# A layer norm's centring moved to GpSimd, and VectorE's convolution taps put in another order

## The chip, the core and the metric

The kernel runs on one core of a Trainium2 chip. A core has five engines with queues of their own: TensorE (PE) multiplies matrices, VectorE (DVE) and ScalarE (ACT) work on rows of elements, GpSimd (POOL) does so too and issues some DMAs, SyncE (SP) here issues the weight DMAs. Engines wait for each other by semaphores alone. The metric is the device time of one execution in microseconds (us); smaller is better. Three runs of the kernel before took 3524.65, 3524.81 and 3528.46 us.

## The reference

All is float32. A first block (mLSTM and a gated spatial unit) takes x of 512 tokens by 2048 features to a new x. The second block puts 16 meta tokens in front (528 tokens in all), applies a layer norm, and then twice this layer:

```python
def _hybrid_layer(h, pos, w_in, ...):
    proj = h @ w_in
    (c_val, c_glu, c_gate, q, k, v, a_gate, r_x, r_gate) = jnp.split(proj, split_pts, axis=-1)
    c = c_val * jax.nn.sigmoid(c_glu)
    c = _causal_depthwise_conv_2(c, conv_dw_w, conv_dw_b)      # 31 taps
    c = jax.nn.silu(_layer_norm(c, conv_ln_g, conv_ln_b))
    y_conv = (c @ conv_pw_w + conv_pw_b) * jax.nn.silu(c_gate)
    ...                                                        # sliding window attention with sinks
    r = _causal_depthwise_conv_2(r_x, lru_conv_w, lru_conv_b)
    r = _rg_lru(r, lru_wa, lru_ba, lru_wx, lru_bx, lru_lambda) # a recurrence over the tokens
    y_lru = r * jax.nn.silu(r_gate)
    mixed = jnp.concatenate([y_conv, y_attn, y_lru], axis=-1) @ w_out
    return _layer_norm(DEEPNORM_ALPHA * h + mixed, ln_post_g, ln_post_b)
```

A layer norm subtracts the mean over the features from each token, multiplies by one over the root of the variance, then by a weight g and adds b. So there are three norms over the full width: the one before the layers (n = 0), the one behind layer one (n = 1) and the one behind layer two (n = 2), whose result is the output.

## The kernel before

Activations lie with features on partitions: a block of 128 features by 528 tokens is one tile row, and 16 blocks (KT) are a full activation. Every large product is done in three passes to keep float32 accuracy: weights and activations are split into a high part (`w_high`, `x_high`, written by ScalarE as a rounding copy) and the rest (`w_low`, `x_low`, written by VectorE as a subtraction). A unit is 16 blocks of the contraction by 256 output features; its weights come in four pieces, and for each piece SyncE's DMA fills `w_raw`, ScalarE does `high(U, j)`, VectorE `low(U, j)`, and TensorE waits for `lo_ready` in `arrive` before it goes through the piece in its first pass (24 matmuls for 128 outputs). Each engine's program is written out by hand in the order in which it runs; nothing reorders it.

**The norms** (`norm` of each engine). The residual lies in `residual` (`res`), its sums were taken along the way. TensorE sums over partitions and ScalarE writes the mean of each token to `norm_mean_bc` (`mub`, semaphore `mu_ok`), VectorE finishes the variance in three operations (L1567, L1569, L1571), TensorE sums again, ScalarE takes the root into `norm_scale_bc` (`lrb`, `ln_rt`, L1059), and VectorE inverts it (L1581). VectorE centres a block (`center`, L1576), six of them ahead (`AHEAD`), and multiplies it by the scale (L1587). ScalarE then writes the block twice, each time with weight and bias: as `y_layer` (L1065) and, in the inner norms n = 0 and 1, rounded as `x_high` (L1068). VectorE subtracts the two into `x_low` (L1595), which TensorE's next unit waits for. Three weight pieces (`low`) are mixed in.

**The attention groups.** A layer has four groups g of four heads. Group g has four units (conv, attention gate, LRU input, and the next group's q), and in their shadow run the attention of its heads, 128 channels of the 31-tap convolution, and 128 channels of the recurrence (LRU). GpSimd does taps 0 to 8 into `y_layer` (`ct`), VectorE the others into `c_partial` (`taps(a0, a1)`, L1689, one operation and one drain each), and adds the two at the end (`c_taken`, L1773). The LRU chain on VectorE waits for `r_act2` from ScalarE (gates, tanh, exp), multiplies three times (L1777 to L1781, `r_w`), waits for ScalarE's root (`r_sqrt`), goes on (L1783), scans over the tokens (L1785) and writes y (L1788, `lru_done`). The next thing in VectorE's loop is `lows(V + 1)`, the four weight pieces of the next group's first unit. Behind the fourth group TensorE sums the convolution's output for its norm (`c_mean`, which waits for `c_taken` of all groups), in the middle of a unit.

Of the kernel before, what the change touches and what calls it, by code (L numbers as in the profile page):

```python
# [21 lines left out]
ACT = mybir.ActivationFunctionType  # L22
# [79 lines left out]
def program(nc, a, out):  # L102
# [14 lines left out]
    with ExitStack() as ctx:  # L117
# [148 lines left out]
        def sem(name):  # L266
# [35 lines left out]
        ln_local, ln_mean, mu_ok, ln_m2, ln_mm, ln_rt, ln_t, y_full = (  # L302
            sem("ln_local"), sem("ln_mean"), sem("mu_ok"), sem("ln_m2"), sem("ln_mm"), sem("ln_rt"), sem("ln_t"), sem("y_full"))
# [91 lines left out]
        def _(pool):  # L395
# [38 lines left out]

            with pool.Fori(0, LAYERS) as l:
                pool.wait_ge(pads_ok, 1)
# [51 lines left out]
                pool.drain()  # L488

# [393 lines left out]
        def _(act):  # L883
# [165 lines left out]
            def norm(n, U=None):  # L1049
# [13 lines left out]
                for d in range(KT):  # L1063
                    act.wait_ge(ln_t, KT * n + d + 1)
                    act.activation(y2[:, d, :], res[:, d, :], ACT.Identity, bias=plc(PL_PB + d), scale=plc(PL_PG + d))\  # L1065
                       .then_inc(y_full, 1)
                    if U is not None:
                        act.activation(xh[:, d, :], res[:, d, :], ACT.Identity, bias=plc(PL_PB + d), scale=plc(PL_PG + d))\  # L1068
                           .then_inc(xh_done, 1)
# [239 lines left out]
        def _(dve):  # L1309
# [241 lines left out]
            def norm(n, U=None):  # L1551
# [22 lines left out]

                def center(d):
                    dve.tensor_tensor(res[:, d, :], res[:, d, :], mub[:], ALU.subtract)  # L1576

                for d in range(AHEAD):
                    center(d)
# [3 lines left out]
                for d in range(KT + 2 if U is not None else KT):  # L1583
                    if d < KT:
                        if d % 4 == 0:
                            dve.drain()
                        dve.tensor_tensor(res[:, d, :], res[:, d, :], lrb[:], ALU.mult).then_inc(ln_t, 1)  # L1587
                        if d + AHEAD < KT:
                            center(d + AHEAD)
# [7 lines left out]
            AHEAD = 6  # L1597
# [11 lines left out]
            with dve.Fori(0, LAYERS) as l:  # L1609
# [35 lines left out]
                with dve.Fori(0, NKV) as g:  # L1645
# [122 lines left out]
                    taps(20, 27)  # L1768
                    attended(1)
                    taps(27, TAPS)  # L1770
                    dve.wait_ge(c_part, G + 1)
                    ct = y2[:, ds(Y_CONV + g, 1), :].squeeze(1)
                    dve.tensor_tensor(ct, ct, cacc[:], ALU.add).then_inc(c_taken, 1)  # L1773

                    dve.wait_ge(r_act2, G + 1)
# [5 lines left out]
                    dve.scalar_tensor_tensor(rth[:], rgx, 1.0, rth[:], ALU.add, ALU.mult).then_inc(r_w, 1)  # L1781
                    dve.wait_ge(r_sqrt, G + 1)
# [118 lines left out]
```

## Time and profile before

| | before |
|---|---|
| runs, us | 3524.65, 3524.81 (median), 3528.46 |
| profiled execution, us | 3524.65, of which span 3522.6 |
| TensorE busy (matmul) | 3354.9 us, 95% |
| VectorE busy | 1702.0 us, 48% |
| ScalarE busy | 1310.0 us, 37% |
| GpSimd busy | 315.4 us, 9% |
| mean granted clock of TensorE | 0.978 |

The shares are averages over the whole run. What a change is worth is seen only where an engine that TensorE waits for is touched. Of the page's 40 slices of 88 us, those of the three norms (about 1,800, 2,640 and 3,480 us) are the ones in which TensorE's digit and its clock fall. In a timeline row the columns are the start and the length in us, the engine, the line, the operation, what it writes and reads, its shape, how many were merged, and in brackets the idle time before it and what ended that. Operations of one engine overlap by a little, so starts are closer than lengths say.

### The profile page before, as it was taken

The page shows a single profiled execution, that of the slowest core. Times are in us where ns is not written, and L with a number is a line of the kernel's source. Part 1 is how long each engine was busy: PE and PEld are TensorE (multiplying, and loading weights), DVE is VectorE, ACT ScalarE, POOL GpSimd, SP SyncE. Part 2 cuts the span into 40 slices and gives each one's busy share as a digit, 9 for nine tenths or more (in the row PEclk, how much of TensorE's full clock was granted, in tenths as well). Part 3 has the DMA queues.
Part 4 walks back from the last instruction along what each step waited for, and adds up shares of the span by engine and source line. Part 5 has one row for each costly group of instructions (what it writes and reads, how often), then busy time and mean ns, then how long its engine had stood idle before and what let it go on. Part 6 is the DMA issues. An engine that isn't in the chain of part 4 may idle for free.

```text
span 3522.6 us, 58033 instructions
## 1 busy us (share of the span) xinstructions
PE 3354.9 (95%) x21518; PEld 3031.3 (86%) x21518; DVE 1702.0 (48%) x2289; ACT 1310.0 (37%) x2069; POOL 315.4 (9%) x320
## 2 busy tenths in 40 slices
PE   6999999999999999899969999999996999999996
PEld 5888988888888888788849999999996999999995
DVE  5332233334443434325683555556545455555555
ACT  3332233233333333323242554545224445545422
POOL 2000000000000000000000331330000214312000
PEclk9999999999999999999979999999997999999997
DMA  5332233233232323322213222223323222221421
GB/s 183 96 90 89 83 95 95 84 95 99 80 101 77 101 77 92 124 95 95 95 54 127 73 74 74 68 72 113 99 72 108 85 74 62 73 73 61 145 95 48
DMA packets 346082, 316.88 MB, mean 90 GB/s; under 512 B 18785, under 2 KB 339321, under 8 KB 344001
## 3 DMA queue, kind: packets, MB, share of 16 engines
q1 hardware_dynamic: 338944, 281.09, 26.2%
q10 hardware_dynamic: 2592, 19.18, 1.4%
q0 software_dynamic: 4400, 14.62, 1.2%
q8 instruction: 98, 1.61, 0.2%
q14 instruction: 48, 0.39, 0.0%
HBM read 297.74 MB, written 17.07 MB: 89 GB/s over the span
## 4 chain that ended last, share of the span: by engine, by line
PE 39%; issue 13%; DVE 3%; ACT 1%; DMA 1%; POOLq 1%; POOL 1%; DVEq 0%; ACTq 0%
PE ps L496 11%; PE ps L497 11%; PE ps L498 11%; PE ps L771 1%; PE ps L730 1%; DMA residual_stream<-y_layer 1%; DVE residual L1576 1%; DVE residual L1587 0%; PE ps L745 0%; PE ps L778 0%; PE ps L802 0%; PE ps L668 0%; PE ps L749 0%; DVE w_low L1314 0%; ACT x_high L1017 0%
## 5 line engine op out<-in xcount | busy, mean ns | idle before, releaser
L496 PE MATMUL ps<-x_high,w_high 128*128 128x264 f32 (+1 forms) x5280 | 1738.3, 329 | 65.9 <-DVE x_low L1595 47.5
L497 PE MATMUL ps<-x_low,w_high 128*128 128x264 f32 (+1 forms) x5280 | 1707.8, 323 | 0.0
L498 PE MATMUL ps<-x_high,w_low 128*128 128x264 f32 (+1 forms) x5280 | 1703.6, 323 | 0.0
L1314 DVE TENSOR_TENSOR w_low<-w_raw,w_high 128x1024 fp32r<-128x1024 f32 x524 | 640.7, 1230 | 1152.1 <-ACT w_high L890 1126.6
L496 PEld LDWEIGHTS ps<-x_high,w_high 128*128 128x128 f32 x5280 | 1000.5, 189 | 155.7 <-DVE x_low L1595 45.9
L497 PEld LDWEIGHTS ps<-x_low,w_high 128*128 128x128 f32 x5280 | 1000.7, 190 | 84.1 <-issue 3.8
L498 PEld LDWEIGHTS ps<-x_high,w_low 128*128 128x128 f32 x5280 | 997.3, 189 | 77.7
L890 ACT ACTIVATE w_high<-w_raw 128x1024 fp32r<-128x1024 f32 x524 | 551.7, 1058 | 730.6 <-PE ps L498 612.4
L502 PE MATMUL ps<-w_high,x_high 128*128 128x256 f32 x1184 | 333.1, 281 | 2.0 <-ACT w_spatial_rowsum L937 2.0
L503 PE MATMUL ps<-w_high,x_low 128*128 128x256 f32 x1184 | 333.1, 281 | 0.0
L504 PE MATMUL ps<-w_low,x_high 128*128 128x256 f32 x1184 | 333.0, 281 | 0.0
L502 PEld LDWEIGHTS ps<-w_high,x_high 128*128 128x128 f32 x1184 | 222.7, 188 | 3.7 <-issue 2.8
L504 PEld LDWEIGHTS ps<-w_low,x_high 128*128 128x128 f32 x1184 | 223.3, 189 | 0.0
L503 PEld LDWEIGHTS ps<-w_high,x_low 128*128 128x128 f32 x1184 | 222.6, 188 | 0.8
L1689 DVE SCALAR_TENSOR_TENSOR c_partial<-c_raw,par,c_partial 128x528 f32<-128x528 f32 x168 | 141.0, 839 | 30.3 <-issue 30.3
L901 ACT ACT_TABLE_LOAD x86 | 110.3, 1283 | 23.7 <-DVE k_roped L1643 11.8
L1657 DVE SCALAR_TENSOR_TENSOR p_block<-ps,shape_constants 128x272 f32<-128x272 f32 (+1 forms) x128 | 51.9, 406 | 136.5 <-PE ps L730 90.6
L427 POOL DMA_DIRECT2D gate_bc<-gate_rows x8 | 4.3, 532 | 1205.6 <-DVE y_m L1469 666.8
L473 POOL TENSOR_TENSOR y_layer<-y_layer,tmp 128x528 f32 x64 | 104.4, 1631 | 9.9 <-issue 9.9
L901 ACT ACTIVATE out_tmp_layer<-ps 128x528 f32<-128x528 f32 x32 | 19.3, 602 | 176.8 <-PE ps L498 176.8
L480 POOL TENSOR_TENSOR c_raw<-c_raw,a_gate_silu 128x528 f32<-128x528 f32 x8 | 8.9, 1118 | 791.1 <-ACT a_gate_silu L901 791.1
L471 POOL TENSOR_TENSOR tmp<-c_raw,par 128x528 f32<-128x528 f32 x64 | 78.1, 1220 | 14.5 <-issue 14.5
(331 smaller groups left out, 2623.9 us busy)
## 6 DMA issues: line engine op xcount, KB each, us to landing
w_raw<-in_w_in SPq DMA_DIRECT2D x776, 256.0 KB, 3.0
w_raw<-in_w_out SPq DMA_DIRECT2D x256, 256.0 KB, 2.9
residual_stream<-y_layer ACTq DMA_DIRECT2D x2, 4224.0 KB, 13.2
residual<-residual_stream ACTq DMA_DIRECT2D x8, 1056.0 KB, 11.5
x_natural<-in_x SPq DMA_DIRECT2D x4, 1024.0 KB, 8.8
x_feature_major<-x_stage POOLq DMA_DIRECT2D x16, 256.0 KB, 4.0
gate_bc<-gate_rows POOLq DMA_DIRECT2D x8, 512.0 KB, 4.5
acc<-x_feature_major POOLq DMA_DIRECT2D x1, 4096.0 KB, 13.3
```

The lines of the kernel that those rows point to most:

```text
L471: pool.tensor_tensor(t1[:], cra[:, j:j + L], wj, ALU.mult)
L473: ins = pool.tensor_tensor(ct, ct, t1[:], ALU.add)
L496: pe.matmul(dst, wh[:, j, kt, wc], xh[:, k, tok], start=first, stop=False)
L497: pe.matmul(dst, wh[:, j, kt, wc], xl[:, k, tok], start=False, stop=False)
L498: return pe.matmul(dst, wl[:, j, kt, wc], xh[:, k, tok], start=False, stop=last)
L502: pe.matmul(dst, xh[:, k, tok], wh[:, j, kt, :], start=first, stop=False)
L503: pe.matmul(dst, xl[:, k, tok], wh[:, j, kt, :], start=False, stop=False)
L504: return pe.matmul(dst, xh[:, k, tok], wl[:, j, kt, :], start=False, stop=last)
L890: act.activation(wh[:, j], raw[:, j], ACT.Copy).then_inc(hi_ready, 1)
L901: act.activation(dst, src, fn, **kw).then_inc(evac, 1)
L1314: dve.tensor_tensor(wl[:, j], raw[:, j], f(wh[:, j]), ALU.subtract).then_inc(lo_ready, 1)
L1689: dve.scalar_tensor_tensor(cacc[:], cra[:, j:j + L], wj, cacc[:], ALU.mult, ALU.add)
```

## The change

Two things. First, in the three norms the 16 centring subtractions go from VectorE to GpSimd, which does them right behind `mu_ok` and counts `ln_sub`; VectorE waits for each, and its multiplication now has the norm's weight in it (scalar_tensor_tensor); ScalarE only adds the bias, and `x_high` becomes a copy of `y_layer` behind a drain. On GpSimd the norm stands in front of the layer's loop over groups. Second, in each group VectorE does taps 20 and 21 behind `attended(1)`, then the first part of the LRU chain, taps 22 and 23, the rest of the chain, and then taps 24 to 30 and the adding up.

```diff
             pool.dma_start(mnat[:], a["meta_tokens_2"]).then_inc(meta_in, 16)
 
+            def norm(n):
+
+                pool.wait_ge(mu_ok, n + 1)
+                for d in range(KT):
+                    pool.tensor_tensor(res[:, d, :], res[:, d, :], mub[:], ALU.subtract).then_inc(ln_sub, 1)
+
             with pool.Fori(0, LAYERS) as l:
+                norm(l)
                 pool.wait_ge(pads_ok, 1)
                 with pool.Fori(0, NKV) as g:
 
@@ -486,6 +494,7 @@
                     taps(6, PTAPS).then_inc(c_part, 1)
                     normed(3)
                 pool.drain()
+            norm(LAYERS)
 
 
         @block.tensor
@@ -1062,11 +1071,10 @@
                         high(U, j)
                 for d in range(KT):
                     act.wait_ge(ln_t, KT * n + d + 1)
-                    act.activation(y2[:, d, :], res[:, d, :], ACT.Identity, bias=plc(PL_PB + d), scale=plc(PL_PG + d))\
-                       .then_inc(y_full, 1)
+                    act.activation(y2[:, d, :], res[:, d, :], ACT.Identity, bias=plc(PL_PB + d)).then_inc(y_full, 1)
                     if U is not None:
-                        act.activation(xh[:, d, :], res[:, d, :], ACT.Identity, bias=plc(PL_PB + d), scale=plc(PL_PG + d))\
-                           .then_inc(xh_done, 1)
+                        act.drain()
+                        act.activation(xh[:, d, :], y2[:, d, :], ACT.Copy).then_inc(xh_done, 1)
 
             with act.Fori(0, LAYERS) as l:
                 U = U_LAYER + N_LAYER * l
@@ -1571,22 +1579,14 @@
                 dve.tensor_tensor(dsqs[:], dsqs[:], dsq[:], ALU.add).then_inc(ln_m2, 1)
                 if U is not None:
                     low(U, 0)
-
-                def center(d):
-                    dve.tensor_tensor(res[:, d, :], res[:, d, :], mub[:], ALU.subtract)
-
-                for d in range(AHEAD):
-                    center(d)
+                dve.drain()
                 dve.wait_ge(ln_rt, n + 1)
                 dve.reciprocal(lrb[:], lrb[:])
                 dve.drain()
                 for d in range(KT + 2 if U is not None else KT):
                     if d < KT:
-                        if d % 4 == 0:
-                            dve.drain()
-                        dve.tensor_tensor(res[:, d, :], res[:, d, :], lrb[:], ALU.mult).then_inc(ln_t, 1)
-                        if d + AHEAD < KT:
-                            center(d + AHEAD)
+                        dve.wait_ge(ln_sub, KT * n + d + 1)
+                        dve.scalar_tensor_tensor(res[:, d, :], res[:, d, :], plc(PL_PG + d), lrb[:], ALU.mult, ALU.mult).then_inc(ln_t, 1)
                     if U is not None and d in (4, 6, 8):
                         low(U, d // 2 - 1)
                     if U is not None and d >= 2:
@@ -1594,7 +1594,6 @@
                         dve.wait_ge(xh_done, norm_fill(n) + e + 1)
                         dve.tensor_tensor(xl[:, e, :], y2[:, e, :], f(xh[:, e, :]), ALU.subtract).then_inc(x_ready, 1)
 
-            AHEAD = 6
             norm_fill = lambda n: (3 + 2 * n) * KT
 
 
@@ -1765,13 +1764,10 @@
                     low(V + 4, 2)
                     taps(19, 20)
                     low(V + 4, 3)
-                    taps(20, 27)
                     attended(1)
-                    taps(27, TAPS)
-                    dve.wait_ge(c_part, G + 1)
-                    ct = y2[:, ds(Y_CONV + g, 1), :].squeeze(1)
-                    dve.tensor_tensor(ct, ct, cacc[:], ALU.add).then_inc(c_taken, 1)
-
+                    taps(20, 22)
+
+                    dve.drain()
                     dve.wait_ge(r_act2, G + 1)
                     rgx = y2[:, ds(Y_LRU + g, 1), :].squeeze(1)
                     dve.tensor_tensor(rcv[:], rcv[:], rgx, ALU.mult)
@@ -1779,6 +1775,7 @@
                     dve.tensor_tensor(rgx, rga[:], rga[:], ALU.mult)
                     dve.drain()
                     dve.scalar_tensor_tensor(rth[:], rgx, 1.0, rth[:], ALU.add, ALU.mult).then_inc(r_w, 1)
+                    taps(22, 24)
                     dve.wait_ge(r_sqrt, G + 1)
                     dve.tensor_tensor(rcv[:], rcv[:], rth[:], ALU.mult)
                     dve.drain()
@@ -1786,6 +1783,10 @@
                     dve.drain()
                     dve.wait_ge(evac, 2 * (V + 3) + 2)
                     dve.tensor_tensor(rgx, rth[:], rgs[:], ALU.mult).then_inc(lru_done, 1)
+                    taps(24, TAPS)
+                    dve.wait_ge(c_part, G + 1)
+                    ct = y2[:, ds(Y_CONV + g, 1), :].squeeze(1)
+                    dve.tensor_tensor(ct, ct, cacc[:], ALU.add).then_inc(c_taken, 1)
 
 
                 C = U + O_CG

```

VectorE at the end of a group, before. The first row is tap 30, `c_partial` is the sum of VectorE's taps; the last row is the next group's first weight piece. Rows of drains and of the loop's end are left out.

```order
L1689 SCALAR_TENSOR_TENSOR c_partial<-c_raw,par,c_partial 128x528
L1773 TENSOR_TENSOR y_layer<-y_layer,c_partial 128x528
L1777 TENSOR_TENSOR r_conv<-r_conv,y_layer 128x528
L1779 TENSOR_TENSOR y_layer<-r_gate_a 128x528
L1781 SCALAR_TENSOR_TENSOR r_tanh<-y_layer,r_tanh 128x528
L1783 TENSOR_TENSOR r_conv<-r_conv,r_tanh 128x528
L1785 SCALAR_TENSOR_TENSOR r_tanh<-r_gate_a,r_conv 128x528
L1788 TENSOR_TENSOR y_layer<-r_tanh,tmp_114 128x528
...
L1314 TENSOR_TENSOR w_low<-w_raw,w_high 128x1024
```

VectorE at the same place now. The first row is tap 21.

```order
L1688 SCALAR_TENSOR_TENSOR c_partial<-c_raw,par,c_partial 128x528
L1773 TENSOR_TENSOR r_conv<-r_conv,y_layer 128x528
L1775 TENSOR_TENSOR y_layer<-r_gate_a 128x528
L1777 SCALAR_TENSOR_TENSOR r_tanh<-y_layer,r_tanh 128x528
L1688 SCALAR_TENSOR_TENSOR c_partial<-c_raw,par,c_partial 128x528
L1688 SCALAR_TENSOR_TENSOR c_partial<-c_raw,par,c_partial 128x528
L1780 TENSOR_TENSOR r_conv<-r_conv,r_tanh 128x528
L1782 SCALAR_TENSOR_TENSOR r_tanh<-r_gate_a,r_conv 128x528
L1785 TENSOR_TENSOR y_layer<-r_tanh,tmp_114 128x528
L1688 SCALAR_TENSOR_TENSOR c_partial<-c_raw,par,c_partial 128x528
...
L1789 TENSOR_TENSOR y_layer<-y_layer,c_partial 128x528
L1322 TENSOR_TENSOR w_low<-w_raw,w_high 128x1024
```

Two taps stand inside the chain now, and seven (six of them left out above) and the adding up behind it, all ahead of the weight piece.

GpSimd between the first block and the groups, before:

```order
L432 DMA acc<-x_feature_major 128x8192
L433 DMA meta_natural<-in_meta_tokens 16x2048
L435 UNCONDITIONAL_BRANCH
L437 UNCONDITIONAL_BRANCH
L437 ISA
L443 ISA
L443 DMA w_a_diag<-in_lru_wa 64x64
```

GpSimd at the same place now, with the centring as one row:

```order
L433 DMA acc<-x_feature_major 128x8192
L434 DMA meta_natural<-in_meta_tokens 16x2048
L442 UNCONDITIONAL_BRANCH
L442 ISA
L440 ISA
L440 TENSOR_TENSOR residual<-residual,norm_mean_bc 128x528 x16
L445 UNCONDITIONAL_BRANCH
L445 ISA
L451 ISA
L451 DMA w_a_diag<-in_lru_wa 64x64
```

Sixteen subtractions stand in front of the loop and of the DMAs of the LRU's weights now; their only wait is the one for the mean.

VectorE in an inner norm from the weight piece on, before:

```order
L1314 TENSOR_TENSOR w_low<-w_raw,w_high 128x1024
L1576 TENSOR_TENSOR residual<-residual,norm_mean_bc 128x528 x6
L1581 RECIPROCAL norm_scale_bc<-norm_scale_bc 128x528
L1587 TENSOR_TENSOR residual<-residual,norm_scale_bc 128x528
L1576 TENSOR_TENSOR residual<-residual,norm_mean_bc 128x528
L1587 TENSOR_TENSOR residual<-residual,norm_scale_bc 128x528
L1576 TENSOR_TENSOR residual<-residual,norm_mean_bc 128x528
...
L1595 TENSOR_TENSOR x_low<-y_layer,x_high 128x528
```

VectorE at the same place now (`par` holds the norm's weight):

```order
L1322 TENSOR_TENSOR w_low<-w_raw,w_high 128x1024
L1584 RECIPROCAL norm_scale_bc<-norm_scale_bc 128x528
L1588 ISA
L1589 SCALAR_TENSOR_TENSOR residual<-residual,par,norm_scale_bc 128x528
L1588 REGISTER_ALU
L1589 SCALAR_TENSOR_TENSOR residual<-residual,par,norm_scale_bc 128x528
L1588 REGISTER_ALU
L1589 SCALAR_TENSOR_TENSOR residual<-residual,par,norm_scale_bc 128x528
L1594 ISA
L1595 TENSOR_TENSOR x_low<-y_layer,x_high 128x528
L1588 REGISTER_ALU
```

No centring is left, neither before the reciprocal nor between the multiplications, and a wait stands ahead of each of the latter.

## Rows read from the trace of the kernel before

**Rows 1.** What TensorE waited for from 1,700 us on: total us, times, longest
```profile
PE ps L496 <- DVE x_low L1595: 47.5, 6, 17.5
...
PE ps L496 <- DVE w_low L1314: 8.8, 4, 2.9
...
PE ps L717 <- ACT q_roped L901: 2.4, 3, 1.0
```

**Rows 2.** Timeline, VectorE, end of the first group: start, length, line, idle before
```profile
2024.31 0.77 DVE L1689 SCALAR_TENSOR_TENSOR c_partial<-c_raw,par,c_partial 128x528 f32<-128x528 f32 x1 [0.17 <-issue]
...
2030.75 0.71 DVE L1777 TENSOR_TENSOR r_conv<-r_conv,y_layer 128x528 f32<-128x528 f32 x1 [4.76 <-ACT r_gate_a L1238]
...
2033.75 0.71 DVE L1783 TENSOR_TENSOR r_conv<-r_conv,r_tanh 128x528 f32<-128x528 f32 x1 [0.71 <-ACT r_tanh L1240]
...
2036.57 1.23 DVE L1314 TENSOR_TENSOR w_low<-w_raw,w_high 128x1024 fp32r<-128x1024 f32 x1
```

**Rows 3.** Timeline, TensorE, first piece of the next unit at three group ends
```profile
2039.85 0.36 PE L496 MATMUL ps<-x_high,w_high 128*128 128x264 f32 x1 [1.68 <-DVE w_low L1314]
...
2042.84 1.95 PE L717 MATMUL ps<-q_roped,shape_constants 128*128 128x264 f32 x8
...
2161.90 0.39 PE L496 MATMUL ps<-x_high,w_high 128*128 128x264 f32 x1 [2.95 <-DVE w_low L1314]
...
2285.84 0.46 PE L717 MATMUL ps<-q_roped,shape_constants 128*128 128x264 f32 x1 [0.66 <-ACT q_roped L901]
```

**Rows 4.** Timeline, VectorE, start of the LRU chain in groups two to four
```profile
2151.52 0.71 DVE L1777 TENSOR_TENSOR r_conv<-r_conv,y_layer 128x528 f32<-128x528 f32 x1 [4.71 <-ACT r_gate_a L1238]
...
2274.86 0.71 DVE L1777 TENSOR_TENSOR r_conv<-r_conv,y_layer 128x528 f32<-128x528 f32 x1 [5.00 <-ACT r_gate_a L1238]
...
2394.60 0.71 DVE L1777 TENSOR_TENSOR r_conv<-r_conv,y_layer 128x528 f32<-128x528 f32 x1 [4.72 <-ACT r_gate_a L1238]
```

**Rows 5.** Timeline, TensorE, the convolution norm's two sums behind the last group
```profile
2398.96 3.72 PE L668 MATMUL ps<-y_layer,ones 128*128 128x264 f32 x16
...
2410.16 1.16 PE L668 MATMUL ps<-c_square,ones 128*128 128x264 f32 x4 [1.68 <-ACT c_square L1253]
```

**Rows 6.** Stretches around a TensorE gap: length, each engine busy (count), clock, DMA
```profile
1426.60:1436.10 9.50, 0.00 (x0) 0.00 (x0) 5.89 (x9) 6.53 (x7) 0.00 (x0) 0.69 0.40 128
1436.10:1440.80 4.70, 4.63 (x12) 3.69 (x13) 4.70 (x5) 4.09 (x5) 0.00 (x0) 0.54 0.00 0
1440.80:1445.50 4.70, 4.70 (x22) 3.83 (x21) 3.55 (x6) 0.00 (x0) 1.03 (x2) 1.00 0.44 115
```

**Rows 7.** Timeline, first inner norm, and a copy behind a drain on ScalarE
```profile
1809.66 3.80 DVE L1576 TENSOR_TENSOR residual<-residual,norm_mean_bc 128x528 f32<-128x528 f32 x6
1813.37 3.45 DVE L1581 RECIPROCAL norm_scale_bc<-norm_scale_bc 128x528 f32<-128x528 f32 x1
...
1847.57 0.71 DVE L1595 TENSOR_TENSOR x_low<-y_layer,x_high 128x528 fp32r<-128x528 f32 x1 [0.73 <-ACT x_high L1068]
...
1810.83 0.70 ACT L1059 ACTIVATE norm_scale_bc<-ps,small 128x528 f32<-128x528 f32 x1 [3.58 <-PE ps L668]
...
2421.26 0.65 ACT L1262 ACTIVATE c_high<-y_layer 128x528 fp32r<-128x528 f32 x1
```

**Rows 8.** The page's costliest groups, two on GpSimd: busy, mean ns, idle before
```profile
L473 POOL TENSOR_TENSOR y_layer<-y_layer,tmp 128x528 f32 x64 | 104.4, 1631 | 9.9 <-issue 9.9
...
L480 POOL TENSOR_TENSOR c_raw<-c_raw,a_gate_silu 128x528 f32<-128x528 f32 x8 | 8.9, 1118 | 791.1 <-ACT a_gate_silu L901 791.1
```

**Rows 9.** Timeline, VectorE and GpSimd at the same time inside a group
```profile
2075.51 1.31 DVE L1689 SCALAR_TENSOR_TENSOR c_partial<-c_raw,par,c_partial 128x528 f32<-128x528 f32 x1 [0.18 <-issue]
...
2075.00 1.26 POOL L468 TENSOR_TENSOR y_layer<-c_raw,par 128x528 f32 x1
```

**Rows 10.** Timeline, ScalarE in the last norm
```profile
3484.79 0.70 ACT L1059 ACTIVATE norm_scale_bc<-ps,small 128x528 f32<-128x528 f32 x1 [4.53 <-PE ps L668]
...
3503.22 4.42 ACT L1065 ACTIVATE y_layer<-residual,par 128x528 f32<-128x528 f32 x6 [0.41 <-DVE residual L1587]
```

More of the change, by code:

```diff
@@ L300, in program @@
             sem("acc_in"), sem("tmp_used"), sem("meta_in"), sem("meta_tr"), sem("meta_ok"))
-        ln_local, ln_mean, mu_ok, ln_m2, ln_mm, ln_rt, ln_t, y_full = (
-            sem("ln_local"), sem("ln_mean"), sem("mu_ok"), sem("ln_m2"), sem("ln_mm"), sem("ln_rt"), sem("ln_t"), sem("y_full"))
+        ln_local, ln_mean, mu_ok, ln_m2, ln_mm, ln_rt, ln_sub, ln_t, y_full = (
+            sem("ln_local"), sem("ln_mean"), sem("mu_ok"), sem("ln_m2"), sem("ln_mm"), sem("ln_rt"), sem("ln_sub"),
+            sem("ln_t"), sem("y_full"))
         res_out = sem("res_out")
```

## The prediction, made before the changed kernel was run

> **What bounds the kernel now.** I read the page first: TensorE is busy almost throughout and no other engine is near it, so a change counts only where it makes TensorE wait longer or shorter. Next came the list of what TensorE waited for from 1,700 us on, where the changed code lies [rows 1]. There the three layer norms stand first: 47.5 us are the blocks of x_low that the two inner norms deliver. The weight splitting on VectorE (w_low) costs 8.8 us in four waits, the rotation 2.4 us in three. The reader should see that attention groups, the home of the second half of the change, hardly stop TensorE at all. So little can be won there, and what can be lost depends on how close w_low is to being late.
>
> For that I read the VectorE timeline around the end of a group beside TensorE's [rows 2, 3]. VectorE waits 4.76 us for ScalarE's r_gate_a, starts the LRU chain at 2030.75, and starts the next group's first w_low piece at 2036.57, done at 2037.80. TensorE starts the unit that needs it at 2039.85. That is 2.0 us of slack. At the next boundary TensorE has none: it waited 2.95 us for the piece.
>
> Third, the inner norm's timeline [rows 7]: VectorE goes from operation to operation there and ends with an x_low at 1848.28, on which TensorE waits.
>
> **Part one: the order in the attention group.** Eleven taps of the depthwise convolution (20 to 30) and the adding up (c_taken) stood ahead of the wait for r_act2. Now two taps stand before it, two inside the chain, seven and the adding up behind it, ahead of the next group's w_low pieces. r_act2 itself cannot come earlier: it is ScalarE's exponential behind TensorE's gate matmuls, and VectorE waits for it today. VectorE will only wait longer: the first tap row to the next is 0.77 + 0.17 = 0.94 us [rows 2], so nine operations fewer leave more idle time of no use.
>
> Behind the wait the delay adds up. Two taps in the chain take 1.88 us and a drain about 0.19, and cover the 0.71 us in which VectorE waited for the square root: +1.36. Seven taps at 0.94: +6.58. The adding up, counted like a tap: +0.94. Sum 8.88 us. The first w_low piece then starts 5.82 + 8.88 = 14.70 us behind the start of the LRU chain, lands 1.23 later, and TensorE starts at +16.0. The four boundaries of a layer:
> - First: 2030.75 + 16.0 = 2046.75 against 2039.85: +6.9.
> - Second [rows 3, 4]: 2151.52 + 16.0 = 2167.5 against 2161.90: +5.6, less 1.0 (the rotation's longest wait [rows 1], which disappears behind the later start) = +4.6.
> - Third: a piece takes 2.99 us, 3.16 with the end of its last matmul; the rotation follows it after 0.66 us at 2285.84, so TensorE started at 2282.0. New 2274.86 + 16.0 = 2290.9: +8.9, less 0.66 = +8.2.
> - Fourth: behind the last group TensorE sums the four blocks of y_layer for the mean at 2398.96 [rows 5], and this waits for c_taken. That now comes at 2394.60 + 14.78 = 2409.38, so +10.5. The 1.68 us that it later waits for c_square go. Today three w_low pieces stand between the mean and the squares; then they are through while TensorE sums, and 48 matmuls (6 us) cover the squares. Should they take as long as now, 7.5 us behind the mean, 1.5 of the 1.68 stay. Net +8.8.
>
> Sum 28.5 a layer, 57.0 for two. The second layer repeats the pattern. Nothing hides this: what TensorE would do next is in its own queue behind the waiting instruction, and the other pieces of w_low, 1.23 us each, keep ahead of its 2.99. The earlier lru_done is even 1.4 us late, not early, since the two inserted taps stand in front of it; on ScalarE it gates only the tail, under TensorE's wait.
>
> **The clock.** TensorE will stand idle 8.6 us at these places (10.5 at the fourth). A stretch shows what such a gap costs [rows 6]: idle from 1426.60 to 1436.10, the granted clock fell to a mean of 0.69; in the next 4.7 us at 0.54, near the lower of its two levels (1.2 of 2.4 GHz), it did 12 matmuls; in the 4.7 us behind that at 1.00, 22 of the same shape. Lost: 10/22 of 4.7 = 2.1 us. The 2.95 us gap of rows 3 left the clock alone. Eight gaps: +17.1. Bounds: 0 if it does not fall; 4.7 × ½ × 8 = 19 if all of that time is at half rate.
>
> **Part two: the norm.** Removed from VectorE: 16 centring subtractions per norm, 0.62 us apart (3.80 for six [rows 7]). They go to GpSimd, which was idle there. The multiplication takes the weight along (scalar_tensor_tensor, same length) and waits for each subtraction. ScalarE loses the scale pointer, and the second output becomes a copy of the first behind a drain. The first is 0.72 us today (4.42 for six [rows 10]), such a copy takes 0.65 [rows 7], with the drain the pair is about 1.5 us and 16 are 24 us, within what VectorE needs below: no cost.
>
> What the page does not show is a full 128x528 subtraction on GpSimd. The nearest rows are the multiplication L480 at 1.12 and the addition L473 at 1.63 in the mean [rows 8]. Alone, 16 at 1.12 are 18 us from 1806.4, ahead of VectorE's need. But they do not run alone. Where both are at work [rows 9], a GpSimd multiplication runs 2075.00 to 2076.26; VectorE's tap starts at 2075.51 and takes 1.31 instead of 0.77, ending 0.56 after it. So VectorE got to its data at about 2076.05, and GpSimd had held it off until then; the GpSimd operation itself is 1.26, longer than the 1.12. I read: an elementwise operation with two SBUF inputs on one waits for the other, and each GpSimd operation costs VectorE about 0.9 to 1.1 us if both have work. The range of the price is 0 (no effect) to 1.63.
>
> The Trainium skill says the same and more sharply (SBUF — State Buffer, section "SBUF: two separate sides"): VectorE with two SBUF inputs and a GpSimd operation reading SBUF share a port pair that one of them holds for its whole instruction. By that rule moving work from VectorE to GpSimd saves nothing here, as a GpSimd subtraction holds the pair longer than the 0.62 it relieves; rows 9 agree. The sum by it is the one that follows; without it the time is rival A's.
>
> The sum, at 1.0: two subtractions get in between the three statistics operations behind the mean, so the variance and ScalarE's root come at 1811.53 + 1.9 = 1813.4, the very time at which the reciprocal starts now (1813.37, as it stood behind six subtractions). It ends at 1816.8; by then 7 subtractions are done, 9 are left. VectorE still has 16 multiplications and 16 x_low at 0.62 (19.8), three w_low at 1.14, their 1.23 less the 0.09 by which operations overlap in rows 7 (3.4), a drain and the 9 subtractions in between (9.0): 1849.2, plus about 2 us for the last block's way through ScalarE: 1851.3 against 1848.28, +3. Ends: 0.87 a piece gives +1.7, 1.3 gives +6; no effect at all gives -7.5 (reciprocal at 1811.6, 24 us of ScalarE pairs, 1840.8). The last norm [rows 10]: root at 3485.49 + 1.9, reciprocal to 3490.9, 16 multiplications (9.9), 8 subtractions in between (8.0), last output +1.8: 3510.6 against 3507.64, +3; -6 without the effect. Three norms: +9.
>
> **Sum.** 57.0 + 17.1 + 9 = +83. On the profiled execution, 3524.65 (its span 3522.6 and 2.05 around it; the median of the runs is 3524.81): 3607.7; I say 3607.
>
> **Rivals.**
> - A, the norms gain: GpSimd does not hold VectorE up. For it: it is idle there and has the time. Against: rows 9. Norms -21 instead of +9: 3577.
> - B, the clock does not fall in gaps of 9 us. Against: rows 6. 3607 - 17 = 3590.
> - C, GpSimd's 16 subtractions run without letting VectorE in. For: they stand in its queue with no wait between. Against: its length of 1.26 in rows 9, which says that it waited too. They then end at 1824, and what follows (two statistics operations, sums and root 2.9, reciprocal 3.5, 23.3 of VectorE) ends at about 1857, +9 a norm: 3607 + 18 = 3625.
> - D, the other side: faster. The late w_low costs nothing because TensorE reaches the unit later than I read, and the norms gain as in A: -21, 3503. It decides at the slack of the first piece: above 8.9 us the part is free, rows 2 to 4 give 2.0, 0 and 0.1.
>
> **How the numbers follow.** Forecast 0.80, A 0.07, B 0.04, C 0.06, D 0.02, and 0.01 for no change. The forecast's own spread is some 12 us, from the subtraction's price (1.7 to 6 a norm) and the clock. The range 3580 to 3624 takes in B and the edges of A and C. A change under 0.2% (7 us) cannot be told from none. Slower 0.97, same 0.01, faster 0.02.
>
> **What would show it.** In the profile after: TensorE waits for w_low seven or more microseconds, three times a layer, and some 10 us once for the conv sum ahead of the mean; the granted clock falls behind each of them; VectorE's wait for r_gate_a grows from 4.8 to 8 us or more; multiplications and x_low in the norm at 1.3 to 1.8 us while GpSimd subtracts, 0.7 after. I would be wrong if VectorE's operations kept 0.7 us beside GpSimd (A), or if w_low came in time.

## The result, and the profile after

The changed kernel takes 3612.92 us (median of 4 runs, 3610.28 to 3614.49), the kernel before beside it 3525.89 us: a ratio of 1.0245, 95% interval 1.0227 to 1.0263, that is 87 us slower. The forecast was 3607 us in a range of 3580 to 3624. The profiled execution took 3614.53 us, its span 3612.9 us; before it was 3524.65 and 3522.6, so the two traces are 90 us apart. TensorE's mean granted clock went from 0.978 to 0.964.

What TensorE waited for from 1,700 us on, after (engine and line <- releaser: us in total, times, longest):

```profile
PE ps L505 <- DVE x_low L1595: 53.0, 8, 22.2
PE ps L505 <- DVE w_low L1322: 50.5, 6, 8.4
PE ps L677 <- DVE norm_difference L1563: 20.7, 3, 8.0
PE ps L677 <- DVE y_layer L1789: 20.4, 2, 10.2
PE ps L677 <- DVE norm_square_sum L1579: 14.6, 3, 4.9
```

Against [rows 1], w_low has grown from 8.8 us in four waits to 50.5 in six, one for each inner group boundary of the two layers. The wait for L1789 is new: it is the adding up of the convolution behind the last group, 10.2 us in each layer. x_low, which the norms deliver, has grown from 47.5 to 53.0. The rotation is gone from the list.

TensorE's timeline after, the first matmul behind each of the four group ends of layer one (start, length, line, idle before and releaser):

```profile
2053.45 0.59 PE L505 MATMUL ps<-x_high,w_high 128*128 128x264 f32 x1 [8.44 <-DVE w_low L1322]
...
2183.52 0.59 PE L505 MATMUL ps<-x_high,w_high 128*128 128x264 f32 x1 [8.40 <-DVE w_low L1322]
...
2313.43 0.59 PE L505 MATMUL ps<-x_high,w_high 128*128 128x264 f32 x1 [8.42 <-DVE w_low L1322]
...
2442.11 0.81 PE L677 MATMUL ps<-y_layer,ones 128*128 128x264 f32 x1 [10.18 <-DVE y_layer L1789]
```

These answer to [rows 3, 5]. Layer two has the same four gaps, 8.44, 8.42, 8.41 and 10.18 us. The six in front of a w_low piece are alike to 0.04 us, where the ones before were 1.68, 2.95 and 0 in layer one. That says that one engine now sets the pace there from a fixed chain. VectorE's timeline shows which:

```profile
2026.45 0.69 DVE L1697 TENSOR_TENSOR y_layer<-ps,a_gate_silu 128x512 f32 x1 [6.37 <-ACT meta_out L1179]
...
2037.59 0.71 DVE L1773 TENSOR_TENSOR r_conv<-r_conv,y_layer 128x528 f32<-128x528 f32 x1 [8.47 <-ACT r_gate_a L1246]
...
2041.85 0.71 DVE L1780 TENSOR_TENSOR r_conv<-r_conv,r_tanh 128x528 f32<-128x528 f32 x1
...
2044.03 0.71 DVE L1785 TENSOR_TENSOR y_layer<-r_tanh,tmp 128x528 f32 x1
...
2050.55 0.77 DVE L1688 SCALAR_TENSOR_TENSOR c_partial<-c_raw,par,c_partial 128x528 f32<-128x528 f32 x1 [0.17 <-issue]
2051.53 0.71 DVE L1789 TENSOR_TENSOR y_layer<-y_layer,c_partial 128x528 f32 x1 [0.21 <-issue]
2052.16 2.36 DVE L1322 TENSOR_TENSOR w_low<-w_raw,w_high 128x1024 fp32r<-128x1024 f32 x2
```

VectorE stands idle for 6.37 and then for 8.47 us (at the second place, the wait for r_gate_a, it was 4.76 before, [rows 2]), runs the LRU chain and only then the seven taps and the adding up. The first w_low piece starts 14.57 us behind the chain's start; it was 5.82.

The stretches around the first gap (start and end, length, then busy time and count of TensorE, its weight loads, VectorE, ScalarE and GpSimd, then TensorE's granted clock, DMA share and GB/s):

```profile
2000.00:2045.10 45.10, 45.01 (x353) 43.74 (x352) 21.65 (x32) 25.70 (x54) 4.21 (x7) 1.00 0.17 49
2045.10:2053.40 8.30, 0.00 (x0) 0.00 (x0) 7.08 (x10) 4.02 (x10) 0.00 (x0) 0.73 0.01 2
2053.40:2058.10 4.70, 4.66 (x21) 4.66 (x22) 3.40 (x3) 0.00 (x0) 0.00 (x0) 0.50 0.59 190
2058.10:2062.80 4.70, 4.70 (x30) 4.44 (x30) 2.46 (x4) 0.00 (x0) 0.00 (x0) 0.89 0.78 260
```

The clock is 1.00 up to the gap, falls inside it (mean 0.73) and stands at 0.50, the lower of the two levels (1.2 of 2.4 GHz), when work is there again.

The first norm, VectorE's timeline after, and with it GpSimd's:

```profile
1808.58 1.65 DVE L1577 SCALAR_TENSOR_TENSOR norm_square<-norm_difference 128x528 f32<-128x528 f32 x1
1810.30 1.64 DVE L1579 TENSOR_TENSOR norm_square_sum<-norm_square_sum,norm_square 128x528 f32<-128x528 f32 x1
1811.87 2.32 DVE L1322 TENSOR_TENSOR w_low<-w_raw,w_high 128x1024 fp32r<-128x1024 f32 x1
1814.90 3.45 DVE L1584 RECIPROCAL norm_scale_bc<-norm_scale_bc 128x528 f32<-128x528 f32 x1 [0.71 <-ACT norm_scale_bc L1068]
...
1824.78 1.79 DVE L1589 SCALAR_TENSOR_TENSOR residual<-residual,par,norm_scale_bc 128x528 f32<-128x528 f32 x1
1826.49 1.80 DVE L1595 TENSOR_TENSOR x_low<-y_layer,x_high 128x528 fp32r<-128x528 f32 x1
...
1836.23 0.76 DVE L1589 SCALAR_TENSOR_TENSOR residual<-residual,par,norm_scale_bc 128x528 f32<-128x528 f32 x1
1836.91 1.22 DVE L1322 TENSOR_TENSOR w_low<-w_raw,w_high 128x1024 fp32r<-128x1024 f32 x1
...
1852.79 0.71 DVE L1595 TENSOR_TENSOR x_low<-y_layer,x_high 128x528 fp32r<-128x528 f32 x1 [0.61 <-ACT x_high L1077]
...
1807.85 27.27 POOL L440 TENSOR_TENSOR residual<-residual,norm_mean_bc 128x528 f32<-128x528 f32 x16 [361.77 <-ACT norm_mean_bc L1064]
```

Until 1835 GpSimd subtracts, and VectorE's operations there are 1.7 us apart, each 1.65 to 1.8 long; behind 1836 the same lines take 0.70 to 0.76. The reciprocal (3.45) is as long as in [rows 7]. The last x_low starts at 1852.79 against 1847.57: 5.22 later, of which 1.46 was there before the norm began (L1575 starts at 1807.80, its counterpart before at 1806.34). The norm is 3.8 us longer.

### The profile page after: what moved, and what is told of

It reads as the page before. It is cut to its first block, busy times and chain, and to the rows that moved or that the text cites. A ratio compares the mean times of both kernels' runs of the same rounds, so it can differ in the third digit from the quotient of the medians.

```text
span 3612.9 us, 58092 instructions
## 1 busy us (share of the span) xinstructions
PE 3373.8 (93%) x21518; PEld 3046.7 (84%) x21518; DVE 1709.8 (47%) x2241; ACT 1303.1 (36%) x2069; POOL 395.2 (11%) x368
## 4 chain that ended last, share of the span: by engine, by line
PE 39%; issue 15%; DVE 3%; ACT 1%; DMA 1%; POOLq 1%; POOL 1%; ACTq 0%; DVEq 0%
PE ps L505 11%; PE ps L506 11%; PE ps L507 11%; PE ps L780 1%; PE ps L677 1%; DVE residual L1589 1%; PE ps L739 1%; DMA residual_stream<-y_layer 1%; PE ps L754 0%; PE ps L787 0%; PE ps L811 0%; PE ps L758 0%; DVE c_partial L1688 0%; DVE x_low L1595 0%; ACT x_high L1026 0%
## 5 line engine op out<-in xcount | busy, mean ns | idle before, releaser
L440 POOL TENSOR_TENSOR residual<-residual,norm_mean_bc 128x528 f32<-128x528 f32 x48 | 79.9, 1699 | 943.5 <-ACT norm_mean_bc L1064 943.5
```

Source lines behind the costliest of these rows:

```text
L440: pool.tensor_tensor(res[:, d, :], res[:, d, :], mub[:], ALU.subtract).then_inc(ln_sub, 1)
```

## The experiments

Ten further kernels were run, each beside the kernel before (medians 3525.97 to 3527.04 us). Times are medians.

**order_only and norm_only: each part alone.** order_only is the kernel before with the changed order in the attention group; norm_only is the kernel before with the changed norm.

```diff
(both edits in short)
order_only (VectorE, group)         norm_only (norms alone)
-  taps(20, 27); attended(1)        +  GpSimd: 16 subtractions, ln_sub
-  taps(27, TAPS); c_taken          +  VectorE: wait ln_sub,
+  attended(1); taps(20, 22)        +    scalar_tensor_tensor with weight
   ... LRU chain, +taps(22, 24) ... +  ScalarE: drain, copy of y2
+  taps(24, TAPS); c_taken
```

> The kernel before with the new order of taps and LRU chain in the groups, norms as before. Theory 1 (the two parts add up; the order costs the late w_low pieces, the late c_taken and the slow clock behind them, 37.5 us a layer between the two traces): 3526 + 75 = 3601 us. Theory 2 (moving the centring gains 21 us, so the order alone must cost more than the whole change): 3634 us.

> The changed norms alone, taps and LRU chain in the old order. Theory 1 (a GpSimd subtraction holds VectorE up for 1.1 us each): +4 us a norm and 1 or 2 us of clock, 3526 + 12 to 15 = 3538 to 3541 us. Theory 2 (relief of VectorE): 3505 us.

Measured: order_only 3598.28 us, ratio 1.0200 (1.0183 to 1.0217), +71.5; norm_only 3539.81 us, ratio 1.0035 (1.0023 to 1.0048), +13.0. Both parts lose, and 84.5 of the 87 us are their sum. order_only carries the same TensorE waits as the changed kernel (w_low 50.5 in six, y_layer 20.3 in two), norm_only the same x_low (53.1 in eight). That settles rivals A and D: the norm does not gain, and the order is not free.

**pieces_first: the next unit's weight pieces ahead of the taps.** On order_only, for the first three groups of a layer (in short; the first group's own pieces stand ahead of the loop):

```diff
-                   lows(V + 1)              # at the head of each group
                    ... .then_inc(lru_done, 1)
+                   lows(V + 5)
                    taps(24, TAPS)
                    ... c_taken
```

> order_only, but in groups one to three the four w_low pieces of the next group's first unit stand directly behind lru_done, ahead of taps 24 to 30 and the adding up; the fourth group as in order_only. Theory 1 (w_low is what TensorE waited for): TensorE's six waits of 8.4 us shrink to 3 us at most and the clock stays up there, 39 - 3 + 15 = 51 us less than order_only; the rotary embedding behind the taps comes 2.4 us late for the first score, six times, 14 us back: about 3564 us. Rival (the late c_taken or the late LRU result is what counts): within 5 us of order_only.

Measured: 3574.26 us, ratio 1.0135 (1.0118 to 1.0152), 24.0 less than order_only. What TensorE waited for from 1,700 us on:

```profile
PE ps L668 <- DVE y_layer L1791: 18.1, 2, 9.1
PE ps L730 <- DVE q_roped L1710: 16.1, 6, 3.4
PE ps L496 <- DVE w_low L1314: 11.1, 6, 2.7
```

w_low fell from 50.5 to 11.1 us in six waits, so it was indeed the work standing ahead of the pieces that made them late. With the taps now behind the pieces, the rotation of the queries (q_roped) comes late, and the first score waits 16.1 us in six places where order_only had no such wait; 14 had been expected. But the gain expected was 37 us and 24.0 came. What failed was the term of the clock: 15 us were to come back with the long gaps gone, and none did. For the same matmuls in the groups of both layers (from the first group's end to the wait for c_gate_silu behind the last) TensorE is busy 789.7 us here and 787.3 in order_only. The two shorter gaps at a boundary lower the clock too (the last section shows the stretches). Taps cost nothing only in VectorE's idle time ahead of the LRU chain, and the change took them out of it.

**busy_wait and busy_wait_short: what the clock costs.** On order_only, TensorE multiplies into a free bank while it would stand idle at the six inner boundaries (its results are used by nothing), with 34 or 17 matmuls:

```diff
                    group(g)
+                   pe.wait_ge(evac, 2 * (U + O_GRP + 4 * g + 5) - 1)
+                   for _ in range(34):      # busy_wait_short: 17
+                       pe.matmul(ps[:, 0, 0:LH], ones[:], f(xh[:, 0, 0:LH]), start=True, stop=True)
```

> order_only, with 34 matmuls of no use (0.22 us each, 7.6 us) on TensorE at the six places where it waits 8.4 us for w_low, into a PSUM bank that is free. Theory 1 (the clock falls in the gap and costs 2.6 us behind it): the granted clock stays at 1.00 there, 6 x 2.6 = 15 us less than order_only, 3586 us. Rival (what is lost behind a gap is not the clock but the restart, or the clock falls for another reason): same as order_only or up to 5 us more.

> order_only with 17 instead of 34 filler matmuls in front of the wait at the six inner group boundaries, so that they end before the wait does: at 0.225 us for each of the two passes that the profile counts (15.29 us for 34) they take 7.65 us of the 8.4. Theory (a wait of 8.4 us costs another 2.6 us through the clock, of order_only's +71.5): the granted clock stays at 1.00 at the six places and the time is 3598 - 6 x 2.6 = 3582 to 3586. Rival (the clock follows something else and what it costs is small): 3596 to 3600.

Measured: busy_wait 3628.80 us, ratio 1.0285 (1.0268 to 1.0302), 30 slower than order_only where 15 less were expected. Its trace shows 408 matmuls for the 204 in the code: each stands there as two of 0.225 us, so 34 lasted 15.3 us and outran the wait by 7. The filling was mis-sized; the clock is 1.00 throughout from 2036 to 2060. With 17 the filling ends inside the wait: 3583.37 us, ratio 1.0162 (1.0145 to 1.0179), 14.9 less than order_only. In its trace the filled stretch, and in that of each kernel the stretch from the restart to the end of the group (same matmuls; columns as above):

```profile
2038.40:2046.90 8.50, 7.70 (x36) 6.24 (x34) 7.23 (x10) 4.25 (x10) 0.00 (x0) 1.00 0.02 4
...
2046.96:2165.99 119.03, 118.09 (x917) 114.43 (x918) 60.27 (x95) 54.86 (x121) 36.35 (x34) 1.00 0.24 72
```

The kernel before, and order_only, from which this kernel differs by the filling alone:

```profile
2039.85:2158.95 119.10, 118.17 (x916) 114.31 (x916) 65.47 (x101) 57.20 (x123) 36.37 (x34) 1.00 0.24 71
...
2050.52:2171.10 120.58, 119.64 (x916) 115.78 (x916) 60.36 (x95) 54.89 (x121) 36.35 (x34) 0.99 0.24 71
...
3052.77:3173.92 121.15, 120.21 (x916) 116.33 (x916) 60.38 (x95) 55.62 (x128) 36.37 (x34) 0.98 0.23 71
```

The changed kernel:

```profile
2053.45:2175.12 121.67, 120.74 (x916) 116.87 (x916) 60.35 (x95) 54.86 (x121) 36.35 (x34) 0.98 0.23 71
2183.52:2305.01 121.49, 120.56 (x916) 116.69 (x916) 60.36 (x95) 55.62 (x128) 36.37 (x34) 0.98 0.23 71
```

The same group lasts 119.10 us before and 119.03 behind a filled gap. Behind an open one it lasts 120.58 to 121.15 in order_only (four such groups) and 121.49 to 121.77 in the changed kernel. So an open gap of 8.4 us costs another 1.5 to 2.1 us behind it in the one trace and 2.4 to 2.7 in the other, and since filling the gap with useless matmuls gives it back, it is the idleness that costs it. That settles rival B. The 14.9 us of the medians would be 2.5 a gap, but not all of it is the gaps' in the traces: there the two kernels are 15.4 apart, of which the stretches behind the six gaps make 11.7; 1.9 lie ahead of the first norm, and 1.7 in a stretch of low clock between the first norm and the groups, which order_only alone has.

**pool_subtract and pool_memset: does GpSimd hold VectorE up, and by what?** The kernel before, with 16 operations on GpSimd from the moment the mean is there, on buffers that VectorE does not use; VectorE waits for them only when its norm is done (in the fill's kernel a subtraction of 16 columns stands first):

```diff
+  pool.wait_ge(mu_ok, n + 1)
+  for d in range(KT):          # with a drain at every second
+      pool.tensor_tensor(tmp2[:, d % 2, :], mub[:], mub[:], ALU.subtract)   # pool_subtract
+      pool.memset(tmp2[:, d % 2, :], 0.0)                                   # pool_memset
```

> The kernel before, with 16 subtractions of two SBUF inputs on GpSimd from the moment the mean is ready in each of the three norms; nothing reads their results, VectorE waits for them only when its own norm work is done. Theory (each such subtraction keeps VectorE from its data for about 1.1 us while both have work, and those during the reciprocal cost less): the norm ends 12 to 15 us later, three norms +36 to +45, 3563 to 3572, and VectorE's operations stand about 1.7 us apart beside them. Rival (VectorE was slowed in the changed norm by its wait for each subtraction's result, not by the traffic): 3527 to 3530.

> As pool_subtract, but GpSimd fills the same buffer with zeros, 16 times, instead of subtracting: it writes SBUF and reads nothing. If it is the reading of two SBUF inputs that holds VectorE up: VectorE's operations stay 0.62 us apart, 3527 to 3531. If any GpSimd operation on SBUF does it, or the mere issue of work there: as pool_subtract in proportion to the fills' length, 3545 to 3572.

Measured: pool_subtract 3558.36 us, ratio 1.0091 (1.0074 to 1.0108), +31.3; pool_memset 3527.83 us, ratio 1.0003 (0.9993 to 1.0013), no change. VectorE and GpSimd in the first norm of pool_subtract:

```profile
1807.13 1.41 DVE L1581 SCALAR_TENSOR_TENSOR norm_square<-norm_difference 128x528 f32<-128x528 f32 x1
...
1825.07 1.57 DVE L1599 TENSOR_TENSOR residual<-residual,norm_scale_bc 128x528 f32<-128x528 f32 x1
1826.56 1.57 DVE L1588 TENSOR_TENSOR residual<-residual,norm_mean_bc 128x528 f32<-128x528 f32 x1
...
1816.82 2.09 POOL L441 TENSOR_TENSOR out_tmp_layer<-norm_mean_bc 128x528 f32<-128x528 f32 x2
```

and in that of pool_memset, while GpSimd fills from 1813.11 to 1822.07:

```profile
1820.53 0.70 DVE L1602 TENSOR_TENSOR residual<-residual,norm_scale_bc 128x528 f32<-128x528 f32 x1
1821.14 0.70 DVE L1591 TENSOR_TENSOR residual<-residual,norm_mean_bc 128x528 f32<-128x528 f32 x1
...
1813.11 8.96 POOL L444 MEMSET out_tmp_layer<- 128x528 f32 x16 [3.66 <-issue]
```

These subtractions share no data and no wait with VectorE, and yet its operations beside them stand 1.49 us apart; beside fills they keep their 0.62. It is not the wait for each subtraction's result that slows VectorE, and not work on GpSimd as such. What differs is that a subtraction reads SBUF, where a fill with no input only writes; it is also the longer operation (1.05 against 0.56 us), and no run tells these two apart. The size was over-estimated (12 to 15 us a norm, measured 31.3 / 3 = 10.4) for two reasons in the trace: these subtractions read one buffer twice and take 1.05 us each during the reciprocal (2.09 for two), where the changed kernel's start 1.26 apart, so a turn of the two engines is 1.49 and not 1.72, and GpSimd paused for some 4 us at its first drain, ahead of 1813.53, where the changed kernel has none.

**weight_moved: the norm's other edit.** The kernel before with the weight in VectorE's multiplication and ScalarE's second output as a copy behind a drain, VectorE still centring:

```diff
-  dve.tensor_tensor(res[:, d, :], res[:, d, :], lrb[:], ALU.mult)
+  dve.scalar_tensor_tensor(res[:, d, :], res[:, d, :], plc(PL_PG + d), lrb[:], ALU.mult, ALU.mult)
-  act.activation(xh[:, d, :], res[:, d, :], ..., bias=plc(PL_PB + d), scale=plc(PL_PG + d))
+  act.drain(); act.activation(xh[:, d, :], y2[:, d, :], ACT.Copy)
```

> The kernel before with only the norm's other edit: the weight goes into VectorE's multiplication (scalar_tensor_tensor) and ScalarE's second output is a copy of the first behind a drain; the centring stays on VectorE. Prediction's step (no cost, since ScalarE's pair takes no longer than VectorE's three operations): 3524 to 3530. Rival (the drain lengthens ScalarE's pair from 1.44 to 1.5 us or more and it becomes the bound): 3 x 1 to 2 us, 3530 to 3533.

Measured: 3527.78 us, ratio 1.0003 (0.9994 to 1.0013). No cost that can be measured, so norm_only's +13.0 belongs to the centring on GpSimd. The DMAs of the LRU's weights, which now stand behind the subtractions, do not show in it: TensorE waits nowhere for them.

**three_on_pool and three_and_weight: the part of the idea that works.** If GpSimd's subtractions cost VectorE nothing beside the reciprocal, give it as many as fit there:

```diff
 GpSimd:  +  pool.wait_ge(mu_ok, n + 1); pool.wait_ge(ln_rt, n + 1)
          +  for d in range(3, 6): centre block d, then_inc(ln_sub, 1)
 VectorE: -  for d in range(6): center(d)
          +  for d in range(3): center(d)
          +  wait ln_sub ahead of the multiplications of blocks 3, 4, 5
```

> The kernel before, but GpSimd centres blocks 3, 4 and 5 of each norm once ScalarE's root is there, that is while VectorE inverts (a single input of 528 values, some 3.5 us); VectorE centres blocks 0 to 2 ahead and 6 to 15 as before. Three subtractions of 1.26 us are 3.8 us, about the reciprocal's length. Theory (a GpSimd subtraction costs VectorE nothing during the reciprocal): VectorE has three subtractions of 0.62 less, the norm ends up to 1.9 us earlier, three norms 3521 to 3525. Rival (the exclusion reaches into the reciprocal or the third subtraction spills over it by a full price of 1.1): 3526 to 3532.

> three_on_pool together with weight_moved. Theory: the gains add, 3519 to 3525. Rival: ScalarE's pair with its drain becomes the bound and takes the gain back, 3525 to 3530.

Measured: three_on_pool 3523.23 us (before 3525.97), ratio 0.9990 (0.9981 to 0.9999); three_and_weight 3522.47 us, the same ratio and interval. VectorE and GpSimd in three_on_pool's first norm:

```profile
1811.78 1.94 DVE L1585 TENSOR_TENSOR residual<-residual,norm_mean_bc 128x528 f32<-128x528 f32 x3
1813.68 3.45 DVE L1590 RECIPROCAL norm_scale_bc<-norm_scale_bc 128x528 f32<-128x528 f32 x1
1817.26 0.93 DVE L1598 TENSOR_TENSOR residual<-residual,norm_scale_bc 128x528 f32<-128x528 f32 x1
...
1813.80 3.82 POOL L440 TENSOR_TENSOR residual<-residual,norm_mean_bc 128x528 f32<-128x528 f32 x3 [367.59 <-ACT norm_scale_bc L1068]
```

Three subtractions take 3.82 us beside a reciprocal of 3.45 that is no longer than before; only their tail touches the next multiplication (0.93 for 0.71). The last x_low starts 39.7 us behind the mean's first use, before 41.2: 1.5 us gained. In the last norm VectorE reaches the reciprocal before the root is there and waits 1.10 us, and 0.5 is left of the gain. Sum of the three norms 3.5, measured 2.7. Both kernels beat the one before by a margin of a tenth of a percent whose interval just stays below 1; which of the two is better these runs don't tell.

## Why the prediction was right, and which of its terms were mis-sized

**What sets the new pace.** This was right. In place of 2.0, 0 and 0.1 us of slack, TensorE waits for w_low at every inner boundary. The first piece was to start 14.70 us behind the LRU chain's start and started at 14.57: taps at 0.94 apart, the drain, the adding up, all as in [rows 2]. TensorE started at 2053.45. Both kernels' gaps in layer one, put side by side: 8.44 + 8.40 + 8.42 + 10.18 = 35.4 after, against 1.68 + 2.95 + 1.68 and the rotation's 1.04 + 0.66 = 8.0 before, +27.4. The prediction had 28.5. In layer two it is 35.5 against 6.5, +28.9. Together 56.3 for 57.0. The second wait behind the last group, for c_square, is gone as expected.

**The clock.** The mechanism was right, the size a little low. For the same matmuls in the groups of both layers, counted as in pieces_first, TensorE is busy 791.0 us against 771.9 before: 19.1 us where the prediction had 17.1. Its 2.1 us a gap came from [rows 6], one gap of 9.5 us, behind which the clock was at 0.54 for 4.7 us and then at 1.00. Here it was at 0.50 for 4.7 us and still at 0.89 in the next 4.7, so the bound of 19 us, "if all of that time is at half rate", was no bound either. And the price is not one number: in order_only, behind the same gap, the clock was at 0.65 and then 1.00, and a gap cost 1.5 to 2.1. The prediction also took from one gap of 2.95 us that a short gap leaves the clock alone. The trace it read shows the contrary at the same boundary in layer two, behind a gap of 2.62 us that ends at 3000.41 (columns as above):

```profile
3000.40:3005.00 4.60, 4.59 (x25) 4.59 (x26) 2.45 (x2) 4.55 (x10) 0.00 (x0) 0.64 0.58 176
```

So the kernel before paid something there already.

**The norm.** The mechanism was right, the term of the sum too small: 3 us a norm predicted, 3.8, 3.8 and 4.1 measured, 11.7 for 9. The working holds up to the reciprocal: two subtractions got in between the three statistics operations, the reciprocal started at 1814.90 (1813.37 and the 1.46 of before the norm make 1814.83), and when it ended seven subtractions were done and nine left. Off was the price, 1.0: two operations that take turns are 1.72 us apart where VectorE alone needs 0.62, so it is 1.10, and nine of them make 0.9 us. The other error is the "same length": the multiplication with the weight is 0.76 long where the one without is 0.70, and the next operation starts 0.68 behind it, not 0.62; sixteen of them make 1.0 us. These two add up to 1.9 us, and only 0.8 shows in an inner norm, because a third error went the other way: the sum lets all 16 x_low pass before it adds the last block's way through ScalarE, while in the trace the two x_low at 1850.86 (1.3 us) run during it. That the inner norm came out so close is in part luck. In the last norm VectorE's 16 multiplications show it as a whole:

```profile
3577.15 20.06 DVE L1589 SCALAR_TENSOR_TENSOR residual<-residual,par,norm_scale_bc 128x528 f32<-128x528 f32 x16
```

20.06 us, where 9.9 for the multiplications and 8.0 for eight subtractions in between were written down.

**What had no term.** Between the norm and the first group the changed kernel lost 1.6 to 1.7 us in each layer, in a further stretch of low clock that the kernel before does not have. After (columns as above), the stretch and what follows it:

```profile
1871.40:1874.80 3.40, 3.40 (x18) 3.40 (x18) 2.87 (x5) 1.85 (x5) 0.00 (x0) 0.50 0.89 270
1874.80:1880.00 5.20, 5.20 (x46) 5.20 (x46) 2.99 (x20) 0.00 (x0) 0.00 (x0) 1.00 0.52 172
```

It is tempting to lay this to the norm's longer wait, but weight_moved, whose norm is no longer than before and whose time is the same, has the stretch at the same place in both layers:

```profile
1867.10:1870.50 3.40, 3.40 (x19) 3.40 (x18) 2.87 (x6) 1.48 (x2) 0.00 (x0) 0.50 0.83 263
```

order_only has it too. What brings it about stays open, and so does whether the change has a part in it. It is 3.3 us for both layers that the sum left out. In the traces, then: gaps 56.3, TensorE's longer busy time in the groups 19.1, norms 11.7, low clock behind the norms 3.3, together 90.4 for the 90.3 of span. (The 1.5 us by which the changed kernel's trace is late ahead of the first norm are made up before the second: there the clock falls in the kernel before alone, to 0.84 from 2436 to 2447.) The prediction's +83 lies 4 us below the +87 of the medians, by an underrated clock and norm and by this stretch.

**The rivals.** A falls with norm_only (+13.0 where it had -21) and pool_subtract. B falls with the clock rows and busy_wait_short. C falls in the trace: GpSimd's sixteen took 27.27 us, not the 18 of a run that lets nobody in. D would have needed 8.9 us of slack. [rows 9] carried the norm: one pair of operations that ran into each other in the kernel before gave the sign and nine tenths of the price. The rule drawn on there, of the Trainium skill (SBUF — State Buffer, section "SBUF: two separate sides"), that one of the two engines holds the shared port pair for its whole instruction, agrees in kind with the turns of 1.72 and 1.49 us and with the untouched 0.62 beside fills, where GpSimd reads nothing. Taken one behind the other at their own paces, 1.26 + 0.62 and 1.05 + 0.62, the two would need 1.88 and 1.67, so the turns measured are 0.16 to 0.18 us shorter than that. No run here looks at the port itself.

## What to carry over

An engine with half its time idle is not free to be reordered: read what its next operation feeds. Here twelve small operations stood ahead of a wait of nearly 5 us at no cost; ten of them, moved behind that wait, put 8.75 us between a late signal and the weights, for which TensorE had 2 us of slack or none. Before moving elementwise work from VectorE to GpSimd, look in the trace for one place where the two overlap and take the lengths there, not those of each alone; what can be moved at a gain is what fits beside an operation that the other does not disturb, as the reciprocal here. And a gap that opens in TensorE's work is to be priced with what the clock takes behind it: 1.5 to 2.7 us on 8.4 here. The length of the gap alone does not tell whether it is due: behind gaps of about 3 us the clock fell at some places and not at others.

## What the runs showed of the hardware

- With both queues full of elementwise work on SBUF inputs, VectorE and GpSimd take turns one for one: VectorE's operations 1.72 us apart beside subtractions that start 1.26 us apart when VectorE is idle or in its reciprocal, 1.49 beside ones of 1.05. The turn is about 0.45 us longer than GpSimd's operation in both. Why 0.45, when VectorE's own pace is 0.62, was not looked into.
- The reciprocal (3.45 us, one SBUF input) neither slows GpSimd's subtractions nor is slowed by them; the weight split of 1024 values (1.22 us alone) takes 2.32 beside them.
- GpSimd's fill of 128x528 (16 in 8.96 us) leaves VectorE's pace as it is.
- Smaller gaps can have the lower clock behind them too. In pieces_first a gap of 2.65 us ends at 2163.87 and one of 3.44 at 2182.33, and both have a stretch at the lower level by them, as the gap of 2.62 us at 3000.41 in the kernel before has; the gap of 2.95 us in [rows 3] left the clock alone. What tells them apart stays open. The stretches in pieces_first:

```profile
2163.30:2166.70 3.40, 2.83 (x13) 2.83 (x14) 1.74 (x2) 3.35 (x12) 0.00 (x0) 0.50 0.43 134
2183.80:2187.20 3.40, 3.40 (x17) 3.40 (x17) 0.00 (x0) 0.00 (x0) 0.00 (x0) 0.50 0.00 0
```
